# The stage between the dense layer and the experts, staged by token tile, with products of a constant tile on TensorE

## The edit

The stage is done by token tile and by channel group. ScalarE takes all squares, in four pieces of 128x512 as their residual adds are done; tile 0 gets its own mean, root and reciprocal. The window sums of tile 0 go ahead of those of tile 1, each 128-channel block has its own semaphore step, and the pooling sums are added to `x` group by group. The pooling scale is multiplied into the pooling weights while the dense layer runs (at step 27 of its 33), the constant matrices are loaded straight into their places, and the pooling weights are split one dense step earlier on ScalarE. The split of the first expert unit moves behind the residual adds. Routing compares raw logits (the row's scale is put into the exponential), finds ranks with one subtraction, one comparison and one sum, and takes an inclusive prefix sum in the rounded type. The split of the normed rows goes from GpSimd to VectorE in four pieces; the softmax and the overflow count go behind the gather and two weight splits. `keep_warm` puts products of a tile of ones on TensorE at three places, 10, 6 and 5 of them.

```diff
...
+                if s == len(DENSE_SEQ) - 2:
+                    act.wait_ge(pool_w_scaled, 1)
+                    split_hi(act, U_POOL)
...
-                if s and U_DENSE + s + 2 < U_MOE:
+                if s and U_DENSE + s + 2 < U_POOL:
                     split_hi(act, U_DENSE + s + 2)
-                if s == N_FB:
-                    act.wait_ge(late_landed, 48)
-                    nc.scalar.activation(poolmat[:, :, :, :], poolmat_in_f32[:, :, :, :], ACT.Copy)\
-                        .then_inc(poolmat_ready, 1)
             split_hi(act, U_MOE)
...
             load_table(ACT.Sqrt, 0)
+            act.wait_ge(empty_stored, 64)
+            act.wait_ge(ffn_added, 1)
+            square(2, 0, 0, 0)
             act.wait_ge(ffn_added, 2)
-            squares(2)
-            root(2)
+            square(2, 0, 1, 1)
+            root_of_tile(0)
+            act.wait_ge(ffn_added, 3)
+            square(2, 1, 0, 2)
             act.wait_ge(rstd_ready, 3)
...
+            token_hi(0, 0)
+            act.wait_ge(ffn_added, 4)
+            square(2, 1, 1, 3)
+            root_of_tile(1)
+            token_hi(1, 0)
+            act.wait_ge(rstd_ready, 4)
+            token_hi(0, 1)
+            token_hi(1, 1)
...
             def round_of_experts(first):
                 gather(first)
+                if not first:
+                    softmax_exp()
                 load_table(ACT.Silu, 1)
...
+                if s == len(DENSE_SEQ) - 6:
+                    where, landed, value = home(U_POOL)
+                    dve.wait_ge(landed, value)
+                    dve.wait_ge(consts_landed, CONSTS)
+                    where = where.rearrange("p (g k n) -> p g k n", g=PG, k=2)
+                    scale = rows[:, 0, :].rearrange("p (g n) -> p g n", g=PG).unsqueeze(2).to_broadcast([P, PG, 2, D // PG])
+                    nc.vector.tensor_tensor(where, where, scale, ALU.mult).then_inc(pool_w_scaled, 1)
...
-            split_lo(dve, U_MOE)
...
+            add_down(0, 0)
+            add_down(0, 1)
+            mean_of_tile(0)
+            add_down(1, 0)
+            invert_tile(0)
+            add_down(1, 1)
+            token_lo(0, 0, 0)
+            mean_of_tile(1)
+            invert_tile(1)
+            token_lo(1, 0, 1)
+            token_lo(0, 1, 2)
+            token_lo(1, 1, 3)
+            for k in range(4):
+                turned_lo(k)
+            add_pooled(0, 0)
+            turned_lo(4)
+            add_pooled(0, 1)
+            turned_lo(5)
+            turned_lo(6)
+            add_pooled(1, 0)
+            turned_lo(7)
+            add_pooled(1, 1)
+            split_lo(dve, U_MOE)
+            for g in range(2, PG):
+                for t in range(TT):
+                    add_pooled(g, t)
...
+            def normed_lo(t, n):
+                cols = slice(n * 512, (n + 1) * 512)
+                at = slice(t * D + n * 512, t * D + (n + 1) * 512)
+                dve.wait_ge(hnsplit_hi, t + 1)
+                nc.vector.tensor_tensor(a_lo[:, at], hn[:, t, cols], a_hi[:, at].bitcast(F32), ALU.subtract)\
+                    .then_inc(hnsplit_lo, 1)
...
+            chain(nc.vector.tensor_copy(lg, ps[0][:, 0:TT * E].rearrange("p (t e) -> p t e", t=TT)))
             other = lg.unsqueeze(2).to_broadcast([P, TT, E, E])
             own = lg.unsqueeze(3).to_broadcast([P, TT, E, E])
-            chain(nc.vector.tensor_tensor(rank3[:, 1], other, own, ALU.is_equal))
-            chain(nc.vector.tensor_tensor(rank3[:, 1], rank3[:, 1], tie[:, :, :].unsqueeze(1).to_broadcast([P, TT, E, E]),
-                                          ALU.mult))
-            chain(nc.vector.tensor_tensor(rank3[:, 0], other, own, ALU.is_gt))
-            chain(nc.vector.tensor_tensor(rank3[:, 0], rank3[:, 0], rank3[:, 1], ALU.add))
-            chain(nc.vector.tensor_reduce(rank, rank3[:, 0], AX.X, ALU.add))
-            nc.vector.tensor_scalar(sel, rank, 2.0, None, ALU.is_lt).then_inc(sel_ready, 1)
+            chain(nc.vector.tensor_tensor(rank3[:, 0], other, own, ALU.subtract))
+            chain(nc.vector.tensor_tensor(rank3[:, 1], rank3[:, 0], bar[:, :, :].unsqueeze(1).to_broadcast([P, TT, E, E]),
+                                          ALU.is_gt))
+            chain(nc.vector.tensor_reduce(rank, rank3[:, 1], AX.X, ALU.add))
+            nc.vector.tensor_scalar(sel_r[:, :, :], rank, 2.0, None, ALU.is_lt).then_inc(sel_ready, 1)
+            normed_lo(0, 0)
...
-            def gather(g):
+            def gather(g, unit_between=None):
                 for n in range(2):
+                    if n and unit_between is not None:
+                        split_lo(dve, unit_between)
                     dve.wait_ge(gather_ready, 4 * gathers_before(g) + 2 * n + 2)
...
                 if first:
                     pick_slots(first, first)
+                    gather(first)
                 else:
-                    split_lo(dve, U_MOE + 1)
-                gather(first)
-                if not first:
+                    gather(first, U_MOE + 1)
                     split_lo(dve, U_MOE + 2)
-                if not first:
+                    softmax_weights()
+                    chain(nc.vector.tensor_scalar(far, slot1[:, :, :], float(P), None, ALU.is_gt))
+                    nc.vector.tensor_reduce(over[:, 0:1], far, AX.XY, ALU.add).then_inc(over_ready, 1)
...
             pick_slots(0, 0)
 
-            chain(nc.vector.tensor_scalar(far, posm[:, :, :], float(P), None, ALU.is_ge))
-            nc.vector.tensor_reduce(over[:, 0:1], far, AX.XY, ALU.add).then_inc(over_ready, 1)
+            for t, n in ((1, 0), (0, 1), (1, 1)):
+                normed_lo(t, n)
             more = round_of_experts(0)
...
+            def keep_warm(bank, times):
+
+                for _ in range(times):
+                    nc.tensor.matmul(bank[:, 0:P], ones[:, :], ones[:, :], start=True, stop=True)
+
+            keep_warm(ps[7], 10)
+            pe.wait_ge(poolmat_ready, 16)
+            for n in range(2):
+                pe.wait_ge(pool_lo_ready, n + 1)
+                for k in range(4 * n, 4 * n + 4):
+                    window(k, 0)
+            pe.wait_ge(pool_lo_ready, 3)
+            for k in range(4):
+                window(k, 1)
+            pe.wait_ge(pool_lo_ready, 4)
+            pe.wait_ge(ffn_added, 4)
             pe.wait_ge(lo_ready, U_POOL + 1)
...
+            for g in range(2):
+                for k in (2 * g, 2 * g + 1):
+                    pe.wait_ge(a_lo_ready, turned_before + k + 1)
+                    window(4 + k, 1)
+                pool_map(g)
             pool_map(2)
...
+            logits(range(KD)).then_inc(logits_ready, 1)
+            keep_warm(ps[4], 6)
+            pe.wait_ge(upto_landed, 16)
             pe.wait_ge(sel_ready, 1)
...
             last.then_inc(prefix_ready, 1)
+            keep_warm(ps[4], 5)
+
             def gather(g):
 
                 for n in range(2):
                     for src, bank in ((a_hi, ps[(3, 5)[n]]), (a_lo, ps[(2, 4)[n]])):
+                        if src is a_lo:
+                            pe.wait_ge(hnsplit_lo, 2 * (n + 1))
...
                 pe.wait_ge(hnsplit_hi, TT)
-                pe.wait_ge(hnsplit_lo, TT)
                 gather(first)
                 if not first:
                     pe.wait_ge(over_ready, 1)
```

More of the change, by code:

```diff
@@ L35 @@
 MASKED = -1e30
+TINY = 2e-38
 SCALE = HD ** -0.5
@@ L128 @@
 START = 1
-CONSTS = 16 * 6
+CONSTS = 16 * 5
 EMPTY = SEQ
@@ L161, in program @@
         iota = sb("iota", [P, SEQ])
-        before = sb("before", [P, TT, SEQ])
+        upto = sb("upto", [P, TT, SEQ], F32R)
         ones = sb("ones", [P, P])
@@ L349, in split_last_lo, with window_bank, pool_bank @@
                                         ALU.subtract).then_inc(ready, 1)
+        def window_bank(k):
+            return ps[4 + k % 4][:, k // 4 * SEQ:(k // 4 + 1) * SEQ]
+        def pool_bank(g, t):
+            return ps[(2 * g + t) % 4][:, 0:SEQ]
         def gathers_before(g):
@@ L479, in _ @@
             pool.wait_ge(o_ready, N_STEP)
-            pool.dma_start(poolmat_in_f32[:, :, :, :].rearrange("p g t n -> p (g t) n"),
-                           poolmat_in.rearrange("g (t p) n -> p (g t) n", p=P)).then_inc(late_landed, 16)
+            pool.dma_start(upto[:, :, :], upto_in.rearrange("(t p) n -> p t n", p=P)).then_inc(upto_landed, 16)
+            pool.dma_start(poolmat[:, :, :, :].rearrange("p g t n -> p (g t) n"),
+                           poolmat_in.rearrange("g (t p) n -> p (g t) n", p=P)).then_inc(poolmat_ready, 16)
             pool.dma_start(inv_count[:, :, :], inv_count_in.rearrange("(t p) g -> p t g", p=P)).then_inc(late_landed, 16)
             pool.dma_start(router_sb[:, :, :], router[0].rearrange("(k p) e -> p k e", p=P)).then_inc(late_landed, 16)
[L486 to L489, removed]
             pool.wait_ge(empty_stored, 64)
@@ new lines, in square, with token_hi, root_of_tile @@
+            def square(m, t, n, q):
```

(171 more changed lines are left out.)

103 lines of the change are left out of this document (29 added, 74 removed).

## The program it belongs to

```python
h = rmsnorm(x, mix_norm[1])
# pooling mixer: 4 channel groups, trailing means over 2/4/8/16 tokens minus the token
y = einsum('bsgc,gcd->bsgd', stack(mean_g(h) - h), pool_w)
x = x + y * pool_scale
h = rmsnorm(x, ffn_norm[1])
top_val, top_idx = top_k(h @ moe_router, 2)      # of 8 experts
gates = softmax(top_val)
x = x + sum over the two experts of gate * (silu(h @ w_gate[e]) * (h @ w_up[e])) @ w_down[e]
out = rmsnorm(x, final_norm)
```

## The kernel as it stood

| what | before |
|---|---|
| time, median of 3 runs (range) | 1544.5 us (1541.79 to 1545.42) |
| the profiled execution | 1542.61 us, span 1540.7 us |
| busy: TensorE, VectorE, ScalarE | 1494.8, 1206.8, 962.6 us |
| chain that ended last, by engine | TensorE 94%, VectorE 4%, ScalarE 1% |
| granted TensorE clock, 504.4 to 515.4 us | 0.87 |
| 515.4 to 523 us | 0.74 |
| 523 to 533 us | 1.00 |
| 533 to 556 us | 0.50 |
| 560 to 600 us | 1.00 |
| `hn` normed rows, two of 128x1024 (L768) | 2.48 us |
| square sum on VectorE, 128x1024 (L750) | 1.22 us |
| `a_lo` split of the normed rows on GpSimd, 128x1024 (L488), each of two | 2.41 us |
| residual add, 128x512 (L921), each | 0.68 us |
| gathered copy to `xg_lo`, 128x512 (L1014), each | 0.69 us |
| weight split on VectorE, 128x2048 (L328), each | 2.29 us |
| routing step with a table of ties (L980), and the shift by the maximum (L975) | 2.35 and 1.84 us |
| other routing steps of 128x128 (L979, L982 to L984), each | 0.29 us |

### Its profile

One profiled execution on the slowest core, in us unless ns is written; L12 is line 12 of the kernel. 1 busy time (PEld: TensorE's weight loads), 2 busy tenths in 40 slices (PEclk: granted clock), 3 DMA queues, 4 the chain that ended last, 5 costly groups with the idle time before them and its releaser, 6 DMA issues.

```text
span 1540.7 us, 21823 instructions
## 1 busy us (share of the span) xinstructions
PE 1494.8 (97%) x8308; PEld 1287.8 (84%) x8308; DVE 1206.8 (78%) x992; ACT 962.6 (62%) x787; POOL 117.9 (8%) x65
## 2 busy tenths in 40 slices
PE   6999999999999789999999999999999999999996
PEld 6999999889999678888888888888888888888885
DVE  7877677664444768888888888888888888888886
ACT  4443444454433557777777777777767777777775
POOL 1333223100000000000000000000000000000000
PEclk9999999999999879999999999999999999999999
DMA  9644443255556379999899899999899999999980
GB/s 381 212 138 137 138 140 134 92 187 189 172 185 263 120 287 368 355 359 405 346 373 399 351 358 401 349 354 409 343 382 380 360 370 378 367 381 358 395 324 30
DMA packets 66093, 449.39 MB, mean 292 GB/s; under 512 B 7648, under 2 KB 8416, under 8 KB 13680
## 3 DMA queue, kind: packets, MB, share of 16 engines
q1 hardware_dynamic: 63536, 440.10, 73.9%
q0 software_dynamic: 2352, 8.43, 2.0%
q10 hardware_dynamic: 144, 0.02, 0.0%
HBM read 440.65 MB, written 7.86 MB: 291 GB/s over the span
## 4 chain that ended last, share of the span: by engine, by line
PE 94%; DVE 4%; issue 1%; DMA 1%; ACT 1%; SPq 0%; DVEq 0%; ACTq 0%
PE bank L368 29%; PE bank L370 29%; PE bank L369 29%; PE bank L1263 2%; PE bank L1400 2%; PE bank L1250 1%; PE bank L1240 1%; DVE rot L845 1%; DVE w_lo L328 1%; DMA raw<-in_units 1%; PE bank L1390 0%; PE bank L1409 0%; PE bank L1283 0%; ACT w_hi L323 0%; PE bank L1156 0%
## 5 line engine op out<-in xcount | busy, mean ns | idle before, releaser
L328 DVE TENSOR_TENSOR w_lo<-raw,w_hi 128x2048 fp32r<-128x2048 f32 x201 | 460.7, 2295 | 152.2 <-ACT w_hi L323 150.9
L323 ACT ACTIVATE w_hi<-raw 128x2048 fp32r<-128x2048 f32 x201 | 384.8, 1915 | 147.3 <-PE bank L370 136.3
L368 PE MATMUL bank<-w_hi,xg_hi 128*128 128x512 f32 x896 | 358.7, 400 | 0.0
L370 PE MATMUL bank<-w_hi,xg_lo 128*128 128x512 f32 x896 | 354.3, 395 | 0.0
L369 PE MATMUL bank<-w_lo,xg_hi 128*128 128x512 f32 x896 | 354.0, 395 | 0.0
L328 DVE TENSOR_TENSOR w_lo<-raw_late,w_hi 128x2048 fp32r<-128x2048 f32 x95 | 217.7, 2292 | 44.9 <-ACT w_hi L323 43.9
L328 DVE TENSOR_TENSOR w_lo<-raw_more,w_hi 128x2048 fp32r<-128x2048 f32 x96 | 219.8, 2290 | 25.5 <-ACT w_hi L323 25.1
L323 ACT ACTIVATE w_hi<-raw_more 128x2048 fp32r<-128x2048 f32 x96 | 184.1, 1918 | 53.4 <-PE bank L370 53.4
L323 ACT ACTIVATE w_hi<-raw_late 128x2048 fp32r<-128x2048 f32 x95 | 181.9, 1914 | 33.6 <-PE bank L370 33.6
L370 PEld LDWEIGHTS bank<-w_hi,xg_lo 128*128 128x128 f32 x896 | 169.0, 189 | 39.6
L369 PEld LDWEIGHTS bank<-w_lo,xg_hi 128*128 128x128 f32 x896 | 169.5, 189 | 37.4
(11 more groups left out here) (187 smaller groups left out, 1903.1 us busy)
## 6 DMA issues: line engine op xcount, KB each, us to landing
raw<-in_expert_units SPq DMA_DIRECT2D x128, 1024.0 KB, 5.2
raw_more<-in_expert_units SPq DMA_DIRECT2D x96, 1024.0 KB, 5.9
raw_late<-in_expert_units SPq DMA_DIRECT2D x96, 1024.0 KB, 4.9
raw<-in_units SPq DMA_DIRECT2D x73, 1024.0 KB, 4.9
hn<-in_expert_units SPq DMA_DIRECT2D x16, 1024.0 KB, 6.7
qkT<-in_xT SPq DMA_DIRECT2D x2, 512.0 KB, 4.6
raw<-in_units SPq DMA_DIRECT2D x2, 512.0 KB, 6.9
x<-in_x SPq DMA_DIRECT2D x1, 1024.0 KB, 9.2
```

The source lines that it names most:

```text
L323: nc.scalar.activation(w_hi[:, u % SPLIT, :], where, ACT.Copy).then_inc(hi_ready, 1)
L328: nc.vector.tensor_tensor(w_lo[:, u % SPLIT, :], home(u, i)[0], w_hi[:, u % SPLIT, :].bitcast(F32), ALU.subtract).then_inc(lo_ready, 1)
L368: nc.tensor.matmul(bank, hi, w[0], start=start, stop=False)
L370: return nc.tensor.matmul(bank, lo, w[0], start=False, stop=stop)
```

## A guess before measuring

TensorE was taken to set the time from the experts on, after waiting in a chain through VectorE and ScalarE. 11.5 - 1.7 - 4.5 gave about 5 us off 1544.5: 1539.5 us, range 1534.5 to 1544.

## Measured

Change in run time: -0.18%.

The changed kernel takes 1541.22 us (median of 20 runs, 1539.37 to 1541.71), the kernel before 1543.95 us (20 runs, 1541.2 to 1545.55): a ratio of 0.9982, 95% interval 0.9976 to 0.9988. That is 2.7 us less, inside the forecast range, and about half of the 5 us that were forecast. The runs of the kernel before fall into two groups, 8 from 1541.20 to 1542.54 us and 12 from 1543.78 to 1545.55; its profiled execution (1542.61 us) lies next to the first.

A forecast was written before the change was run, and what follows sets the result against it.

The forecast's parts named there:

- Once TensorE reaches the first expert unit, every saving ahead of it is kept to the end: From the experts on: TensorE sets the time, so savings before the first expert unit carry through in full.
- the sum: Whole kernel: 11.5 us gained up to the gather, less 1.7 and 4.5 us lost, about 5 us faster.
- About 11.5 us up to the gather: Before the gather: about 2.5 us saved to the end of pooling sums and 9 us in norm and routing.
- GpSimd's split slowed two routing steps: Routing: beside GpSimd's split, two tiny steps took 1.84 and 2.35 us instead of 0.3; the split is removed.
- 1.7 us lost in the dense layer: Dense layer: pooling weights' late landing and scaling put the dense transpose at about 488.1 instead of 486.41.
- 3 to 5 us lost at the overflow count: Before the first expert unit: TensorE waits for the count, about 10.5 to 12.5 us after the pick, costing 3 to 5.
- VectorE, not the gather, ends the wait: Wait before the first expert unit: VectorE ends it, though constant products may keep the gather at full clock.
- The strongest way to a slower kernel: Pooling weights land 4 us later because expert loads share the queue, routing gains half: 1546 us; slower had chance 0.06.

The follow-up runs named there:

- the spacer of 416 bytes: Changed kernel with 416 bytes per partition added ahead of the experts' buffers, so they start at a multiple of 512 bytes again: 1537.59 us, ratio to before 0.9958.

## Review

### Why the forecast held up to the experts and was nearly twice too large at the end

The main cause of the outcome: the new stage hands TensorE the first expert product 5.9 us earlier, and the experts then run 3.1 us longer (950.1 us against 947.0), because a new tile and an enlarged one moved the experts' stationary operands, with the buffers around them, by 96 bytes. 5.9 - 3.1 is 2.8 us; 2.7 us were measured. The 5.9 leaves out 1.08 us by which the profiled execution of the changed kernel reached the stage late, its clock having been 0.83 instead of 1.00 over 20 to 30 us; the two profiled executions lie 2.0 us apart with it. With the operands and all buffers near them put back to a multiple of 512 bytes, and nothing else, the changed kernel took 1537.59 us instead of 1541.22 and the experts 947.0 us again. The kernel before, with its operands moved by 32 bytes and its raw buffers left in place, took 1548.07 us instead of 1544.22 and its experts 950.6 us.

- **Once TensorE reaches the first expert unit, every saving ahead of it is kept to the end.** This is the step that failed. It held that the experts' pace is a property of code that the change leaves alone. The pace also depends on where the buffers begin, and the change adds a tile and enlarges another ahead of them. No term of the sum stood for it; it measured 3.1 us.
- **About 11.5 us up to the gather.** 10.6 us: 7.6 by the chains (546.54 to 538.96), 1.08 for the late execution, 1.9 for the dense layer, whose last transposes come later by that (501.13 to 504.15, less 1.08). That the sum came so near is luck in part, for its two parts missed in opposite directions. 2.5 us were forecast to the end of the pooling sums, and 5.4 measured by the last pooling add (528.08 instead of 530.50), corrected for the same two; the norm and the routing were to give 9 us and gave 5.2. With the constant products left out 9.5 us pass from the last add to the first product of the gather instead of 10.6, but so they do with the overflow count put ahead of the gather, where the constant products are there; so what keeps this stretch from the 9 us stays open.
- **GpSimd's split slowed two routing steps.** Right. Before, this split (two instructions of some 2.4 us) filled 536.83 to 541.62 us on GpSimd, and a step of 128x128 on VectorE took 2.33 us beside its second half; steps of that size outside it took 0.29 us, and one at 539.12, where the first half ends, 0.28. With the split gone the step in its place takes 0.29 us. The page "SBUF — State Buffer" of the Trainium skill (section "SBUF: two separate sides") describes one lock for the port pair that the two engines share, taken for a whole instruction, by VectorE instructions with two inputs in SBUF against a GpSimd instruction that reads it. This trace agrees: the step of 2.33 us ends at 541.76, right after the split.
- **1.7 us lost in the dense layer.** The pooling weights land 4.9 us after the split that frees their slot, and the scaling takes 2.29 us; the dense transposes came at 489.18 us, which is 488.10 without the late 1.08, against 486.41: 1.7 us. With the scaling put two steps later TensorE's gap there is gone and the kernel took 1539.32 us, 1.9 us less, with intervals that just overlap.
- **3 to 5 us lost at the overflow count.** From the gather to the first product 10.15 us pass instead of 7.42, so 2.7 us, with TensorE idle for 6.0 us; the sum had 4.5. With the count alone put ahead of the gather the kernel took 1536.74 us, 4.5 us less. In the traces 2.9 us of that come from the hold itself, as the first expert unit then overlaps the splits and the softmax, and 1.0 from a gather that began earlier at a higher clock.
- **VectorE, not the gather, ends the wait.** So for the changed kernel, where the gather ran at a granted clock of 0.99 and took 3.8 us. Without the constant products it took 7.10 us at 0.50 and stood on the chain; the kernel took 1541.92 us, 0.7 us more, which the intervals do not clear of zero. With the scaling put later it also took 7.1 us at 0.50 and stood on the chain, though the constant products were there. So the step holds where the gather runs at the full clock, and not at 0.50. The constant products give little, and the pooling sums ran at 1.00 without them.
- **The strongest way to a slower kernel: weights that land 4 us later and a routing that gains half, 1546 us.** One of the two happened: the weights landed after 4.9 us, against 4.8 for such loads before, but norm and routing gave little more than half of their 9 us. By the terms of the sum the two would give 1548 us (1539.5 + 4 + 4.5) rather than 1546, if the half is of the 9.

### What to carry to other kernels

Where a change touches the list of buffers, compare the pace of stages that it leaves alone, mark to mark, before looking for stalls: here an even loss of 0.3% over a long stage took back 3.1 of the 5.9 us gained ahead of it. Try the start of a long product's stationary operand as a parameter of its own. And when work is moved behind a gather to shorten the way to it, look at who waits for the moved work next; a count of two steps of 0.17 us held TensorE for 6.0 us once it stood behind two weight splits and a softmax.

### What the runs showed of the hardware that was not expected

How fast TensorE runs products of 128x512 in float32 depends on the byte at which their stationary operands begin, with TensorE busy throughout, the clock at 1.00 and the weight loads at 188 to 189 ns in all cases. A mark is a turn of the hidden activations, a block the way from one to the next over six weight units:

| start of the gathered tokens past a multiple of 512 bytes | block mean | first to last mark | kernels |
|---|---|---|---|
| 0 | 17.22 us | 947.0 us | before; changed with the spacer of 416 bytes |
| 32 | 17.28 us | 950.6 us | before, operands moved |
| 64 | 16.97 us | 933.9 us | before, operands moved |
| 96 | 17.28 us | 950.1 us | changed, and three variants of it |
| 128 | 16.86 us | 928.6 us | before, operands moved; changed, operands moved |

From the worst to the best of the five starts it is 22 us, eight times what the change brought. The groups of the kernel before, 675 to 1500 us (shapes, count, busy us and mean ns of one):

```profile
L368 PE MATMUL bank<-w_hi,xg_hi 128*128 128x512 f32 x768 | 306.7, 399 | 0.0
...
L368 PEld LDWEIGHTS bank<-w_hi,xg_hi 128*128 128x128 f32 x768 | 144.9, 189 | 31.9
```

The same groups with the operands 128 bytes further on:

```profile
L369 PE MATMUL bank<-w_hi,xg_hi 128*128 128x512 f32 x783 | 309.2, 395 | 0.0
...
L369 PEld LDWEIGHTS bank<-w_hi,xg_hi 128*128 128x128 f32 x782 | 146.9, 188 | 29.4
```

These products gain 4 ns, those of the other two passes 5 (395 to 390), the loads at most 1. In the same run the products whose stationary operand is the y halves, which did not move, still start 233 ns after one another (232 in the kernel before), and those with the gathered tokens every 227 ns: what counts is where a product's own stationary operand begins, not the tiles that moved along. The page "TensorE: Matmul & The Clock Gate" of the Trainium skill (section "Step-by-step: what each phase is for") says that loading the next weights "doesn't steal SBUF read bandwidth from the running matmul", as each has a read port of its own. By that rule alone one would not expect the start of the stationary operand to matter to the product that runs beside its load; here it does, by 22 us in 950, and the measurement decides. What stands behind it stays open: the moving operand stayed where it was in every run, so a start counted from a multiple of 512 bytes is not told apart from one counted from the moving operand's own start, and no other start was tried.
